# Conditioning slots interleaved with the slots of the mixers' projections, in four column groups, and top-k rounds placed between weight splits

### Which function is being tuned?

```
cond = silu(c)                                     # one row of 1024
for l in range(2):
    mod = cond @ w_ada[l] + b_ada[l]               # 1024 x 6144
    sh1, sc1, g1, sh2, sc2, g2 = split(mod, 6)
    h = rms_norm(x, g_norm_mix[l]) * (1 + sc1) + sh1
    z = h @ w_in[l]                                # 1024 x 2884
    aq, ak, av, iq, ik, iw, bq, bf, bi, bg, cuv = split(z)
    a_out = dsa_mixer(aq, ak, av, iq, ik, iw)      # index scores, top 64 of the keys, attention
    b_out = hgrn2_mixer(bq, bf, bi, bg)            # gated recurrence
    c_out = gmlp_mixer(cuv)
    x = x + g1 * (concat(a_out, b_out, c_out) @ w_out[l])
    h = rms_norm(x, g_norm_ffn[l]) * (1 + sc2) + sh2
    x = x + g2 * (swiglu(h) if l == 0 else moe_swiglu(h))
```

### What does the change do?

The slots of the conditioning vectors 2, 4 and 3 are put between the 12 slots of the in-projection, one after each, and those of vector 5 between the 4 slots of the out-projection. PE multiplies a conditioning slot right after the projection's slot ahead of it. `vector` uses four column groups of 32 and 256 columns instead of two of 64 and 512, and adds the bias with a matmul of its own. The in-projection takes the group of the index heads first; the index scores are made after its fourth slot, ACT reads them out with the ReLU, and DVE makes the top-k rounds in portions between its splits. ACT takes over the evacuation of the in-projection from DVE. ACT and DVE split the first two slots of the out-projection ahead of and behind the attention.

```diff
+            def high_place(self, k):
+
+                return (self.split(k) - self.began - 1) % HI
+
+            def high_before(self, k):
+
+                left = HI
+                while left:
+                    k -= 1
+                    if k < 0:
+                        return None
+                    left -= k not in self.whole
+                return k
...
+        def in_turn(x, y):
+
+            assert len(x) == len(y)
+            return [slot for pair in zip(x, y) for slot in pair]
...
-                s[f"ada{l}5"], s[f"ada{l}5_rest"] = slots[:FIRST_PART], slots[FIRST_PART:]
-                s[f"in{l}"] = linear_slots(a["w_in"][l], IN_DIM)
-                s[f"out{l}"] = linear_slots(a["w_out"][l], D)
+                    s[f"ada{l}{v}"] = [(2, D, rows(a["w_ada"][l], 2 * q, 2, v * D, D)) for q in range(KC // 2)]
+                own = linear_slots(a["w_in"][l], IN_DIM)
+                own = own[2:4] + own[0:2] + own[4:]
+                s[f"in{l}"] = in_turn(own, s[f"ada{l}2"] + s[f"ada{l}4"] + s[f"ada{l}3"])
+                s[f"out{l}"] = in_turn(linear_slots(a["w_out"][l], D), s[f"ada{l}5"])
...
-        ORDER = ["ada01", "ada00", "in0", "ada02", "ada04", "ada03", "ada05", "out0", "ada05_rest", "ada11", "ffn0", "ada10", "in1",
-                 "ada12", "ada14", "ada13", "ada15", "out1", "ada15_rest", "moe",
+        ORDER = ["ada01", "ada00", "in0", "out0", "ada11", "ffn0", "ada10", "in1", "out1", "moe",
...
+                def rows_of_group(gi):
+                    f, nf = IN_GROUPS[gi]
+                    bank = 2 * (gi % 2)
+                    act.wait_ge(w_used, at(name, 2 * gi + 1) + 1)
+                    act.activation(z[:, :, f:f + nf], ps[:, bank:bank + 2, 0:nf], ACT.Copy).then_inc(lin_evac, 1)
+
+                for i in range(12):
+                    if i and i % 2 == 0:
+                        rows_of_group(i // 2 - 1)
+                    upto(at(name, min(i + 3, 11)))
...
+                    if i == 4:
+                        index_parts()
+                        vec_row(first)
...
+                rows_of_group(5)
+                vec_row(first + 2)
                 if l:
                     log_of_sigmoid(h_t1)
-                copy_heads(headsT.rearrange("p n t -> p (n t)"), [(4, 512), (5, 512), (6, 512), (7, 256)], P)
-                act.wait_ge(w_used, base + len(SL[f"in{l}"]))
+                upto(at(f"out{l}", 1))
                 act.wait_ge(lin_evac, 6 + 8 * l)
                 act.activation(z[:, :, BG:BG + BD], z[:, :, BG:BG + BD], ACT.Silu).then_inc(gate_silu, 1)
                 act.activation(z[:, :, CU:CU + 2 * C_DIM], z[:, :, CU:CU + 2 * C_DIM], ACT.Gelu).then_inc(gelu_uv, 1)
-                first = 6 * l + 2
-                vec_row(first)
-                vec_row(first + 1)
-                vec_over_rows(first)
-                vec_row(first + 2)
...
-            def linear(name, blocks=TB, between={}):
+            def linear(name, blocks=TB, between={}, after_slot=None):
 
                 f = gi = 0
-                slots = SL[name]
+                slots = SL[name][::2] if after_slot else SL[name]
...
             def vector(i, first=0, last=KC // 2):
 
-                out_ = ps[:, VEC_BANK[i], :]
+                out_ = ps[:, VEC_BANK[i], 0:D // 4]
                 for q in range(first, last):
                     k = n[0]
                     assert k == VEC_SLOTS[i][q]
                     pe.wait_ge(raw_full[k % RAW], 16 * (k // RAW + 1))
                     n[0] += 1
-                    w = raw[:, k % RAW, :].rearrange("p (c s f) -> p c s f", c=2, s=2)
+                    w = raw[:, k % RAW, :].rearrange("p (c j f) -> p c j f", c=2, j=4)
                     for c in range(2):
-                        for s in range(2):
-                            done = pe.matmul(out_[HD * s:HD * s + HD, :],
-                                             condT[:, 2 * q + c:2 * q + c + 1].to_broadcast([P, HD]), w[:, c, s, :],
-                                             start=q == 0 and c == 0, stop=q == KC // 2 - 1 and c == 1)
+                        for j in range(4):
+                            done = pe.matmul(out_[32 * j:32 * j + 32, :],
+                                             condT[:, 2 * q + c:2 * q + c + 1].to_broadcast([P, 32]), w[:, c, j, :],
+                                             start=q == 0 and c == 0, stop=False, tile_position=(0, 32 * j))
+                    if q == KC // 2 - 1:
+                        pe.wait_ge(ld_bias[i % 2], 16 * (i // 2 + 1))
+                        for j in range(4):
+                            row = slice(32 * j, 32 * j + 1)
+                            done = pe.matmul(out_[32 * j:32 * j + 32, :], ident[row, row].to_broadcast([1, 32]),
+                                             bias_of[row, i % 2, :], start=False, stop=True,
+                                             tile_position=(32 * j, 32 * j))
                     done.then_inc(w_used, 1)
...
+                def index_scores():
+                    pe.wait_ge(heads_sb, got(heads_sb, 2))
...
+                def beside(i):
+                    columns(KC - 1)
+                    if i == 2:
+                        head_columns([IQ, IQ + P, None], 1)
+                    if i == 5:
+                        pe.wait_ge(idx_taken, got(idx_taken))
+                        head_columns([AQ, AQ + P, AQ + 2 * P, None], 0)
+                    if i in (4, 8):
+                        pe.wait_ge(vec_rows, first + i // 4)
+                    vector(first + i // 4, i % 4, i % 4 + 1)
+                    if i == 3:
+                        index_scores()
+
+                linear(f"in{l}", after_slot=beside)
+                pe.wait_ge(heads_sb, got(heads_sb, 2))
                 pe.wait_ge(lin_evac, got(lin_evac, 0))
-                first = 6 * l + 2
-                vector(first)
-                vector(first + 1)
-                over_rows(first)
-                vector(first + 2)
-                pe.wait_ge(idx_taken, got(idx_taken))
-                pe.wait_ge(vec_made, 4 * l + 1)
...
+                over_rows(first)
+                to_columns(mix, 3, bank=4, blocks=False)
+
+                def beside_out(i):
+                    columns(KC - 1)
+                    if i == 1:
+                        over_rows(first + 1)
+                    vector(6 * l + 5, i, i + 1)
+
+                pe.wait_ge(vec_made, 4 * l + 1)
+                linear(f"out{l}", after_slot=beside_out)
                 pe.wait_ge(vec_made, 4 * l + 2)
-                vector(6 * l + 5, 0, FIRST_PART)
-                to_columns(mix, 3, bank=4, blocks=False)
-                linear(f"out{l}")
                 over_rows(first + 2)
-                vector(6 * l + 5, FIRST_PART)
...
+                def rounds(b, times):
+                    s = idx_of[b]
+                    for _ in range(times):
+                        step(dve.max(top8, s))
+                        step(dve.match_replace(s, top8, s, GONE))
...
+                for i in range(12):
+                    upto(at(name, min(i + 2, 11)))
+                    if i == 0 and l:
+                        bounds_begun()
+                    if i == 1 and l == 0:
+                        first_angles()
+                    if i == 2:
+                        index_heads()
+                        if l:
+                            bounds_summed()
+                    if i == 4:
+                        attention_heads()
+                    if i == 5:
+                        dve.wait_ge(idx_taken, got(idx_taken))
+                        weighed(0)
+                        rounds(0, 2)
+                    if i == 6:
+                        rounds(0, 4)
+                    if i == 7:
+                        rounds(0, 2)
+                        chosen_keys(0)
+                        weighed(1)
+                    if i == 8:
+                        forget_begun()
+                        rounds(1, 2)
+                    if i == 9:
+                        rounds(1, 3)
+                    if i == 10:
+                        forget_made()
+                        rounds(1, 0 if l else 2)
+                    if i == 11:
+                        rounds(1, 3 if l else 1)
+                        chosen_keys(1)
+                sent(lin_evac, 6)
...
-                for b in range(TB):
-                    W = (b + 1) * P
-                    dve.wait_ge(idx_scores, got(idx_scores))
-                    rel = idx_rel.rearrange("p (h w) -> p h w", h=4)
-                    pairs = idx_rel.rearrange("p (j k w) -> p j k w", j=2, k=2)
-                    for k in range(2):
-                        ts(pairs[:, :, k, 0:W],
-                           ps[:, 4 + 2 * b + k, :].rearrange("p (h w) -> p h w", h=2)[:, :, 0:W],
-                           HD ** -0.5, ALU.mult, 0.0, ALU.max)
-                    if b == 0:
-                        beat().then_inc(idx_taken, 1)
```

(188 more changed lines are left out.)

80 lines of the change are left out of this document (35 added, 45 removed).

### What does the profiler show before the change?

The page is one execution under the profiler, slowest core; times in us unless marked ns, Lnnn a source line. Parts: engine busy times, 40 slices in busy tenths (PEclk is TensorE's granted clock), DMA queues, the critical chain, the costliest instruction groups (busy, mean ns, idle before and its releaser), DMA issues.

```text
span 2425.5 us, 30428 instructions
## 1 busy us (share of the span) xinstructions
PE 2294.7 (95%) x12469; PEld 1889.2 (78%) x12469; DVE 1840.0 (76%) x2251; ACT 1330.8 (55%) x1351; POOL 34.1 (1%) x62
## 2 busy tenths in 40 slices
PE   7989999888899999999999999997889999888999
PEld 4766999657588888888888888886768997656998
DVE  4766554775788989898888888985737887775887
ACT  4334443452477777777777777764444434475432
POOL 1000000000100000000000000000000000000000
PEclk9989999996999999999999999997979999889999
DMA  9636655580599999999999999993405554402553
GB/s 341 230 139 206 199 191 183 193 289 29 169 356 373 365 346 354 370 361 349 360 375 355 342 364 375 364 350 121 156 29 176 189 191 134 150 1 94 180 189 105
DMA packets 281283, 584.43 MB, mean 241 GB/s; under 512 B 12030, under 2 KB 86892, under 8 KB 281008
## 3 DMA queue, kind: packets, MB, share of 16 engines
q1 hardware_dynamic: 277600, 572.33, 66.9%
q0 software_dynamic: 3536, 10.08, 1.3%
HBM read 581.32 MB, written 1.05 MB: 240 GB/s over the span
## 4 chain that ended last, share of the span: by engine, by line
PE 84%; DVE 9%; ACT 3%; DMA 2%; issue 1%; DVEq 0%; POOL 0%; ACTq 0%; POOLq 0%
PE ps L1290 24%; PE ps L1292 24%; PE ps L1291 24%; DVE w_lo L1920 2%; PE ps L1343 2%; DMA raw<-in_w_ada 1%; PE ps L1678 1%; PE ps L1407 1%; PE ps L1445 1%; PE ps L1422 1%; PE ps L1534 1%; PE ps L1695 1%; ACT arena L1001 1%; DVE arena L1937 1%; DVE arena L2142 1%
## 5 line engine op out<-in xcount | busy, mean ns | idle before, releaser
L904 ACT ACTIVATE w_hi<-raw 128x2048 fp32r<-128x2048 f32 x500 | 948.5, 1907 | 433.2 <-PE ps L1292 312.0
L1920 DVE TENSOR_TENSOR w_lo<-raw,w_hi 128x2048 fp32r<-128x2048 f32 x500 | 1117.7, 2272 | 33.7 <-ACT w_hi L904 30.3
L1290 PE MATMUL ps<-w_hi,xT_hi 128*128 128x512 f32 (+4 forms) x1184 | 464.8, 393 | 17.6 <-DVE w_lo L1920 7.2
L1291 PE MATMUL ps<-w_lo,xT_hi 128*128 128x512 f32 (+4 forms) x1184 | 458.9, 388 | 0.0
L1292 PE MATMUL ps<-w_hi,xT_lo 128*128 128x512 f32 (+4 forms) x1184 | 458.8, 387 | 0.0
L1290 PE MATMUL ps<-xT_hi,w_hi 128*128 128x256 f32 x1056 | 299.7, 284 | 4.4 <-DVE xT_lo L1971 4.4
L1292 PE MATMUL ps<-xT_hi,w_lo 128*128 128x256 f32 x1056 | 299.6, 284 | 0.0
L1291 PE MATMUL ps<-xT_lo,w_hi 128*128 128x256 f32 x1056 | 299.5, 284 | 0.0
L1290 PE MATMUL ps<-w_hi,aT_hi 128*128 128x512 f32 (+1 forms) x744 | 287.9, 387 | 1.4 <-DVE aT_lo L2282 1.4
L1291 PE MATMUL ps<-w_lo,aT_hi 128*128 128x512 f32 (+1 forms) x744 | 287.6, 387 | 0.0
L1292 PE MATMUL ps<-w_hi,aT_lo 128*128 128x512 f32 (+1 forms) x744 | 287.2, 386 | 0.0
(11 more groups left out here) (369 smaller groups left out, 2403.8 us busy)
## 6 DMA issues: line engine op xcount, KB each, us to landing
raw<-in_moe_w_gate SPq DMA_DIRECT2D x112, 1024.0 KB, 5.7
raw<-in_moe_w_up SPq DMA_DIRECT2D x112, 1024.0 KB, 5.4
raw<-in_moe_w_down SPq DMA_DIRECT2D x112, 1024.0 KB, 5.7
raw<-in_w_ada SPq DMA_DIRECT2D x48, 1024.0 KB, 5.9
raw<-in_f_w_up SPq DMA_DIRECT2D x44, 1024.0 KB, 5.0
raw<-in_f_w_down SPq DMA_DIRECT2D x22, 1024.0 KB, 5.0
raw<-in_w_in SPq DMA_DIRECT2D x20, 1024.0 KB, 6.9
raw<-in_a_w_in SPq DMA_DIRECT2D x12, 1024.0 KB, 5.3
```

What stands on the lines that cost most here:

```text
L904: act.activation(w_hi[:, k % HI, 0:size], raw[:, r, 0:size], ACT.Copy).then_inc(ring.w_hi_ready, 1)
L1290: pe.matmul(out_, lh, rh, start=start, stop=False)
L1291: pe.matmul(out_, lh, rl, start=False, stop=False)
L1920: dve.tensor_tensor(w_lo[:, k % RAW, 0:size], raw[:, k % RAW, 0:size], w_hi[:, k % HI, 0:size].bitcast(F32), ALU.subtract).then_inc(ring.w ...
```

### How long did it take before?

| what | value |
|---|---|
| device time, median of three runs | 2421.96 us (2421.34 to 2425.33) |
| profiled execution, its own time | 2427.28 us |
| span of the profile | 2425.5 us |
| busy PE / PEld / DVE / ACT | 2294.7 / 1889.2 / 1840.0 / 1330.8 us |
| chain that ended last, by engine | PE 84%, DVE 9%, ACT 3%, DMA 2%, issue 1% |
| granted clock of TensorE, mean | 0.961 |
| one split of a slot, ACT `w_hi` / DVE `w_lo`, mean | 1907 / 2272 ns |

### What was predicted before the run?

The prediction took the path to run through PE, with DMA setting the conditioning stretches, 50 us in both layers, that would leave it. Savings of 2 x (5 + 4 + 3.5) + 3, about 28 us, gave 2394 us, range 2374 to 2412.

### Faster or slower?

Run time went up by 2.5%.

The changed kernel takes 2483.86 us (median of four runs, 2481.15 to 2487.53) against 2423.64 us for the kernel before beside it: 1.0254 times as long, with a 95% interval of 1.0229 to 1.0279. It is about 60 us slower. The profiled execution has a span of 2485.2 us, against 2425.5 us, and a mean granted clock of 0.943, against 0.961.

The account below looks back on a forecast made before the run.

Parts of the forecast that it names:

- index scores and short waits some 3 us: In each in-projection: index scores and short waits add some 3 us, beside 10.5 us for 12 conditioning slots.
- The strongest rival named: Conditioning slots: groups of 32 columns don't overlap, 24 slots cost 63 us more, time 2457 us; chance of slower 0.06.
- The estimate of 0.87 us: Conditioning slots in the in-projection: four column groups halve 1.75 us a slot to 0.87, so 12 slots add 10.5 us.
- DMA's rate: In the in-projection: the doubled slots ask for about 340 GB/s, under the 378 seen.
- ACT's uncovered work behind the in-projection: Behind the in-projection: two splits, two table loads and two activations take 8 us, layer 1's logarithms 4 us more.
- The net of 5 us per layer ahead of the attention: In-projection and conditioning stretch of each layer: 5 us saved net by moving the slots and top-k.
- Some 7.5 us per layer: Out-projection: earlier splits save 4 us per layer; 3 to 4 of vector 5's 5.32 us go, summed as 3.5.
- The 2 us or so forecast at the start: At the start: shorter copies and vectors give some 2 us, as also ahead of the dense layer.

### Why was the prediction wrong?

**The main cause.** The change made the kernel 60 us slower because ACT, which does its work in program order, waits in each step of the in-projection for the weights of the slot three ahead, to split them, before it does the small copies that PE is waiting for. (A slot is one load of weights, mostly 1 MB; ACT and DVE split a projection slot into a high and a low part before PE can use it, and the lookahead is how many projection slots ahead of its other work an engine does so.) Since a conditioning slot now lies behind each projection slot, the ring of six places that all loads go through holds only three projection slots. So the slot three ahead can begin to load only when PE has finished the projection slot that it is working on.

PE was idle for 7.24, 6.21, 8.80 and 5.52 us in the in-projection of layer 0, 27.8 us in all, and for 27.7 us in that of layer 1. The chain of waits has a load (5.0 us, 3.9 us for a smaller last slot) and ACT's split of it ahead of the last three; ahead of the first it has DVE's split in front of the rope. With the lookahead shortened by one slot on ACT and DVE and all else equal, the in-projection of layer 0 fell from 118.42 to 84.56 us, that of layer 1 from 119.72 to 83.67 us, and the kernel from 2483.86 to 2415.95 us, 0.9971 of the time before (0.9951 to 0.9991). Shortened on ACT alone it took 2434.38 us, with one wait of 10.5 us for DVE left in layer 0; on DVE alone it took 2487.2 us.

Of the 53.6 us by which layer 0's in-projection grew, 33.9 went with the shorter lookahead; the other 19.7 are the work put into it. Of the 33.9 us, 27.1 are idle time of PE (27.80 us with the change, 0.73 with the shorter lookahead). The other 6.8 are longer busy time for the same 534 matmul records (90.62 and 83.83 us), and go with a lower clock: the mean granted clock there was 0.87 and 0.97, and a conditioning slot that took 1.07 us in steady work took 1.93 or 1.94 us right behind a wait, at 1.2 instead of 2.4 GHz.

The Trainium skill, page "PSUM — Partial Sum Buffer", section "Engine vs sequencer instructions", states that the queues of ScalarE and VectorE are strictly first in, first out. The trace agrees: ACT was idle for 14.43 us ahead of one split, until its load had landed, and the copies that PE waited for ran right behind it.

**The step that failed: "index scores and short waits some 3 us" in each in-projection.** The forecast counted how much work each engine had and what rate DMA needed. It did not follow a single slot through the ring: which slot's use frees which load, which engine stands first at that load, and what else is in that engine's program behind it. An in-projection of 64.8 us was forecast to become 78 us and became 118.4 us. In place of some 3 us for index scores and waits, the waits alone were 27.8 us in layer 0 and 27.7 us in layer 1; 0.7 and 0.6 us of them stayed with the shorter lookahead.

**The strongest rival named, that 32-wide column groups don't overlap (2457 us), was not the reason,** although the time is even beyond it. A conditioning slot took 1.07 us in steady work, not 3.5. The estimate of 0.87 us was low: twelve slots at 1.07 us and the bias matmuls of three vectors at 0.63 us make 14.7 us per in-projection, where 10.5 were counted. The turn from one kind of slot to the other adds about 0.2 us: behind a conditioning slot the first of a projection slot's products takes 0.43 us in the chain of waits, the others 0.23 us. The Trainium skill, page "TensorE: Matmul & The Clock Gate", section "Why this matters for your kernels", has small matmuls in separate column groups run beside each other, 2.38 times as fast with three tiles; the trace agrees in kind, with a slot 1.6 times as fast at four groups as at two (1.75 to 1.07 us).

**DMA's rate was no limit, as forecast.** Some 340 GB/s were expected in the in-projection, under the 378 GB/s seen before. With the lookahead shortened on both engines layer 0's drew 291 GB/s and PE waited for no load. With the change as it stands it drew 211 GB/s: DMA wasn't short of rate but of free places, and the load at 95.02 us began as PE finished a projection slot.

**ACT's uncovered work behind the in-projection was judged within 2 us.** Splits, two table loads, SiLU and GELU were forecast at 8 us and 4 us more in layer 1. From the in-projection's end to the first exponential 9.9 and 13.8 us passed, in which ACT was busy 9.76 and 13.66 us.

**The net of 5 us per layer ahead of the attention was a wrong sum.** Even by the forecast's own terms (24.6 - 10.5 - 3 - 8 in layer 0, 25.5 - 10.5 - 3 - 12 in layer 1) it was 3 and 0 us. With the shorter lookahead, without the waits, the in-projection grew by 19.7 and 17.6 us and the stretch behind it shrank by 18.3 and 17.7 us: nothing was gained there. What the moved slots give up, the conditioning matmuls and ACT's uncovered work take back. This and the out-projection (next) are why even without the waits the kernel came to 2416 and not to the forecast 2394 us.

**The out-projection was overrated.** Some 7.5 us per layer were forecast. From the start of the out-projection to the dense layer, layer 0 took 41.0 instead of 44.9 us, and the whole from the attention's first exponential to the first expert in layer 1 took 4.4 us less. Behind the out-projection the chain of waits of the changed kernel runs through the norm on DVE and ACT, which the change does not shorten; before, it ran through the conditioning vectors, and in layer 0 a load. The 2 us or so forecast at the start were not seen: the first in-projection began at 40.78 instead of 39.77 us, and at 40.1 to 42.2 us in the four variants of the change.

**Top-k rounds and head work between the splits do little harm.** With the 12 conditioning slots put back behind the in-projection, and head work and rounds still between the splits, the in-projection took 71.3 us and the kernel 2430.06 us, with two waits of 8.8 and 8.5 us for a row that this variant had put behind a split on ACT.

### What carries over to other kernels?

When a second stream of slots is put into a ring, check the lookahead of every engine that counts in slots of the first stream against the places left to that stream: three slots ahead did little harm here with six projection slots in the ring (an in-projection of 71.3 us) and blocked with three (118.4 us). Before pricing an interleaving, follow one slot: which use frees it, which engine waits for its load, and what lies behind that wait in the engine's program. An idle engine ahead of a load, with short copies behind it that PE waits for, is how this looks in a trace.

### What was unexpected of the hardware?

A wait of PE cost more than its length. The index scores (`L1706`, 16 records) took 2.93 us right behind an idle time of 6.21 us; with the lookahead one slot shorter, without the wait, they took 1.58 us:

```profile
73.10 1.58 PE L1706 MATMUL ps<-arena 64*128 64x128 f32 x16
```

Conditioning slots took 1.93 or 1.94 us right behind a wait instead of 1.07. The granted clock (column PEclk, behind the busy times of PE, PEld, DVE, ACT and POOL) is 0.50 right behind the waits of 6.21 and 8.80 us, and 1.00 in the steady slot at 112.71 us:

```profile
86.10:89.00 2.90, 2.90 (x17) 2.08 (x17) 2.87 (x6) 0.85 (x1) 0.00 (x0) 0.50 0.01 3
103.80:105.70 1.90, 1.90 (x17) 0.63 (x17) 1.79 (x5) 0.00 (x0) 0.00 (x0) 0.50 0.00 0
112.75:113.75 1.00, 1.00 (x18) 0.42 (x17) 0.00 (x0) 0.00 (x0) 0.00 (x0) 1.00 0.70 100
```

In layer 0's in-projection, against the shorter lookahead, 27.1 us of idle time came with 6.8 us of longer busy time, 33.9 us in all.
